# Two transformer blocks on one core: the borders between layers walked in two halves of 256 tokens

### Which function is being tuned?

```python
# first_block: two layers (MLA attention, then sliding-window attention), each
    x = layernorm(alpha * x + y, ln_mix_g[l], ln_mix_b[l])          # y: the attention's output @ w_o
    x = layernorm(alpha * x + mlp(x), ln_mlp_g[l], ln_mlp_b[l])     # relu(x @ w_up)**2 @ w_down, 4096 wide
# second_block: one layer
    h = rmsnorm(x, g[0])
    proj = h @ w_in                                                 # mLSTM, diff attention, retention, gates
    ...
    y = y @ w_out
    x = x + rmsnorm(y, g[1])
    h2 = rmsnorm(x, g[2])
    a, u = split(h2 @ w_ffn_in)
    x = x + rmsnorm((silu(a) * u) @ w_ffn_out, g[3])
```

### What does the change do?

At each of the five borders the last two chunks are walked together, so that tiles 0 and 1 are finished after half of their products and tiles 2 and 3 after the rest. Tiles 0 and 1 are transposed behind the last products, into four banks that hold two feature blocks of 256 tokens each. The next layer's first chunk is computed by halves of 256 tokens, with the products that need XH first and those that need XL later, and the transposes of tiles 2 and 3 between them. Other banks are used for the transposes, ACT and DVE write XH and XL by halves, the first passes of two loops are taken out of the loops, and at post the roots move from GpSimd to ScalarE and the gain is multiplied in on the way out of PSUM.

```diff
--- before.py
+++ after.py
...
+    def edge_bank(name, half, p):
+        phase, rounds = {"ln0": ("wo0", 2), "ln1": ("mlp0", 8), "ln2": ("wo1", 2), "pre": ("pre", 0), "post": ("wout", 2)}[name]
+        _, ra, _, n0, _, _ = BASE[phase]
+        if p < 2:
+            u = n0 + 2 * half + p
+            return C[u % 2], c_free[u % 2], u // 2
+        x = 2 * half + p - 2
+        return A[x], a_free[x], ra + rounds
...
+        def tokens_edge(c, rnd, xh, xl, name, done):
+            pe.wait_ge(lo_ready, c + 1)
+            for t, kh in ((0, 0), (1, 0), (0, 1), (1, 1), (2, 0), (3, 0), (2, 1), (3, 1)):
+                wh, wl = grid(WH[slot(c + kh)], 4, 512), grid(WL[slot(c + kh)], 4, 512)
+                if kh == 0:
+                    pe.wait_ge(a_free[t], rnd)
+                elif t == 0:
+                    pe.wait_ge(lo_ready, c + 2)
+                for j in range(4):
+                    k = 4 * kh + j
+                    m = mm3(A[t][:], xh[:, k, tok(t)], xl[:, k, tok(t)], wh[:, j, :], wl[:, j, :], k == 0, k == KD - 1)
+                if t == 3:
+                    m.then_inc(chunk_done, 1)
+                elif kh:
+                    m.then_inc(tok_done, 1)
+            for x in range(2):
+                edge_turn(name, x, done)
+        def edge_turn(name, t, done):
+            half = t // 2
+            pe.wait_ge(*done(t))
+            for k in range(KD):
+                bank, free, n = edge_bank(name, half, k // 2)
+                if t % 2 == 0 and k % 2 == 0:
+                    pe.wait_ge(free, n)
+                r = nc.tensor.transpose(bank[:, 256 * (k % 2) + P * (t % 2):256 * (k % 2) + P * (t % 2) + P], Y[:, t, tok(k)], ident[:])
+                if t % 2 and k % 2:
+                    r.then_inc(turned, 1)
+        def features_edge(c, use, name, done, apart=P):
+            wh, wl = grid(WH[slot(c)], KD, 256), grid(WL[slot(c)], KD, 256)
+            pe.wait_ge(lo_ready, c + 1)
+            for m in range(2):
+                pe.wait_ge(b_free[m], use)
+            def high(half, k, m):
+                at, cols = slice(256 * half, 256 * half + 256), slice(apart * m, apart * m + P)
+                mm(B[m][:, at], wh[:, k, cols], XH[:, k, at], k == 0, False)
+                mm(B[m][:, at], wl[:, k, cols], XH[:, k, at], False, False)
+            def low(half, k, m):
+                at, cols = slice(256 * half, 256 * half + 256), slice(apart * m, apart * m + P)
+                return mm(B[m][:, at], wh[:, k, cols], XL[:, k, at], False, k == KD - 1)
+            def lows_of_first(ks):
+                for k in ks:
+                    _, free, n = edge_bank(name, 0, k // 2)
+                    pe.wait_ge(free, n + 1)
+                    for m in range(2):
+                        low(0, k, m)
+            for k in range(KD):
+                pe.wait_ge(turned_hi, turn(name, k // 2 + 1))
+                for m in range(2):
+                    high(0, k, m)
+            lows_of_first(range(4))
+            edge_turn(name, 2, done)
+            lows_of_first(range(4, KD))
+            edge_turn(name, 3, done)
+            for m in range(2):
+                for k in range(KD):
+                    pe.wait_ge(turned_hi, turn(name, 4 + k // 2 + 1))
+                    high(1, k, m)
+                for k in range(KD):
+                    _, free, n = edge_bank(name, 1, k // 2)
+                    pe.wait_ge(free, n + 1)
+                    r = low(1, k, m)
+                r.then_inc(feat_done if m == 0 else chunk_done, 1)
...
             pe.wait_ge(b_free[0], (n + 1) // 2)
             pe.wait_ge(b_free[1], n // 2)
-        tokens_full(BASE["wo0"][0], BASE["wo0"][1], XH, XL)
...
+        tokens_half(BASE["wo0"][0], 0, BASE["wo0"][1], XH, XL)
+        tokens_edge(BASE["wo0"][0] + 2, BASE["wo0"][1] + 1, XH, XL, "ln0", normed("ln0"))
...
+            features_edge(c0, rb // 2, first, first_done)
+            up(0, (1, 2, 3))
+            down(0, 0)
+            down(0, 1)
+            with pe.Fori(1, 3) as i:
+                up(i, range(4))
+                down(i, 0)
+                down(i, 1)
+            up(3, range(4))
+            down(3, 0)
+            tokens_edge(c0 + 30, ra + 7, YH, YL, last, last_done)
...
-            r.then_inc(feat_done if m == 0 else chunk_done, 1)
+        features_edge(c0, rb // 2, "pre", pre_done, 4)
...
+            if n == 0:
+                features_edge(c, use, "post", post_done)
+                features(c + 1, slot(c + 1), XH, XL, use + 1)
...
+        def hi_half(name, half, pairs, g=None, b=None):
+            for p in pairs:
+                act.wait_ge(turned, turn(name, 4 * half + p + 1))
+                bank = edge_bank(name, half, p)[0]
+                for e in range(2):
+                    k, dst = 2 * p + e, XH[:, 2 * p + e, 256 * half:256 * half + 256]
+                    if b is not None:
+                        x = nc.scalar.activation(dst, bank[:, 256 * e:256 * e + 256], ACT.Identity, bias=vec[:, b + k:b + k + 1])
+                    else:
+                        x = copy(dst, bank[:, 256 * e:256 * e + 256], vec[:, g + k:g + k + 1])
                 x.then_inc(turned_hi, 1)
...
-        def normalize(name, t):
-            deviation(name, t)
+        def scaled(name, t):
             act.wait_ge(norm_inverse, norm(name, t + 1))
             copy(Y[:, t, :], Y[:, t, :], stat(RS + t)).then_inc(norm_scaled, 1)
-        splits(BASE["wo0"][0] + 1, 3)
-        for t in range(T):
-            normalize("ln0", t)
-        hi_transposed("ln0", XH, b=ln_b(0))
+        def norm_edge(name, n, c):
+            for t in range(2):
+                deviation(name, t)
+                scaled(name, t)
+            split(c)
+            hi_half(name, 0, (0, 1), b=ln_b(n))
+            deviation(name, 2)
+            hi_half(name, 0, (2, 3), b=ln_b(n))
+            scaled(name, 2)
+            deviation(name, 3)
+            scaled(name, 3)
+            hi_half(name, 1, range(4), b=ln_b(n))
+        splits(BASE["wo0"][0] + 1, 2)
+        norm_edge("ln0", 0, BASE["mlp0"][0])
...
+        deviation("ln3", 0)
+        then_root("pre", 0)
+        deviation("ln3", 1)
+        over_root("pre", 0)
+        then_root("pre", 1)
+        split(BASE["if"][0])
+        over_root("pre", 1)
+        hi_half("pre", 0, (0, 1), g=NG0)
+        deviation("ln3", 2)
+        hi_half("pre", 0, (2, 3), g=NG0)
+        then_root("pre", 2)
+        deviation("ln3", 3)
+        over_root("pre", 2)
+        then_root("pre", 3)
+        over_root("pre", 3)
+        hi_half("pre", 1, range(4), g=NG0)
...
+        def product_root(t):
+            product_squares(1, t)
+            act.wait_ge(s_("out_ss"), T + t + 1)
+            act.wait_ge(s_("out_half"), t + 1)
+            nc.scalar.activation(stat(RS + t), stat(SS + 4 + t), ACT.Sqrt, bias=stat(SS + t)).then_inc(s_("out_root"), 1)
+        split(c0 + 1)
+        split(c0 + 2)
+        for t in range(T):
+            product_squares(0, t)
+        split(c0 + 3)
+        product_root(0)
+        product_root(1)
+        for t in range(2):
+            then_root("post", t)
+            over_root("post", t)
+        split(c0 + 4)
+        product_root(2)
+        hi_half("post", 0, range(4), g=NG2)
+        then_root("post", 2)
+        product_root(3)
+        over_root("post", 2)
+        then_root("post", 3)
+        over_root("post", 3)
+        hi_half("post", 1, range(4), g=NG2)
...
+        def lo_half(name, half, pairs, at, op):
+            for p in pairs:
+                dve.wait_ge(turned_hi, turn(name, 4 * half + p + 1))
+                bank, free, _ = edge_bank(name, half, p)
+                for e in range(2):
+                    k, cols = 2 * p + e, slice(256 * half, 256 * half + 256)
+                    x = stt(XL[:, k, cols], bank[:, 256 * e:256 * e + 256], vec[:, at + k:at + k + 1], f32(XH[:, k, cols]),
+                            op, ALU.subtract)
                 x.then_inc(free, 1)
...
+        def root_inverse(name, t):
+            dve.wait_ge(s_(name + "_root"), t + 1)
+            nc.vector.reciprocal(stat(H_R + t), stat(H_R + t)).then_inc(s_(name + "_r"), 1)
...
-        def norm_steps(ln, n, t):
+        def norm_edge(ln, n, t, c):
             moments(ln, t)
             centred(ln, n, t)
-            if n == 3:
-                for u in ([t - 1] if 0 < t < T - 1 else [t - 1, t] if t == T - 1 else []):
-                    dve.wait_ge(s_("pre_root"), u + 1)
-                    nc.vector.reciprocal(stat(H_R + u), stat(H_R + u)).then_inc(s_("pre_r"), 1)
+            if t == 1:
+                if n == 3:
+                    root_inverse("pre", 1)
+                split(c)
+            elif t == 3 and n < 3:
+                lo_half(ln, 0, range(4), ln_b(n), ALU.add)
+                lo_half(ln, 1, range(4), ln_b(n), ALU.add)
+            elif t == 3:
+                lo_half("pre", 0, (0, 1), NG0, ALU.mult)
+                root_inverse("pre", 3)
```

(174 more changed lines are left out.)

4 lines of the change are left out of this document (1 added, 3 removed).

### Where does the old version spend its time?

The page is one execution under the profiler, slowest core; times in us unless marked ns, Lnnn a source line. Parts: engine busy times, 40 slices in busy tenths (PEclk is TensorE's granted clock), DMA queues, the critical chain, the costliest instruction groups (busy, mean ns, idle before and its releaser), DMA issues.

```text
span 2555.6 us, 29026 instructions
## 1 busy us (share of the span) xinstructions
PE 2456.4 (96%) x11544; PEld 2020.8 (79%) x11544; DVE 1108.5 (43%) x1431; ACT 880.4 (34%) x1403; POOL 131.3 (5%) x189
## 2 busy tenths in 40 slices
PE   7799999999989999998999999999999999999997
PEld 7577788887877888886888888888877787788886
DVE  3454733446565543346455322223246524333334
ACT  3232422323443332234444323332245534422222
POOL 3000200001000200000000000000000001000001
PEclk9999999999989999998999999999999999999999
DMA  5512333232211323322222222222321122232321
GB/s 160 75 55 66 116 99 99 98 98 82 91 42 52 115 97 98 98 98 66 68 80 74 95 96 82 82 83 83 103 67 50 63 87 91 84 105 85 98 98 66
DMA packets 187046, 220.05 MB, mean 86 GB/s; under 512 B 20531, under 2 KB 141568, under 8 KB 186832
## 3 DMA queue, kind: packets, MB, share of 16 engines
q1 hardware_dynamic: 183200, 206.13, 25.6%
q0 software_dynamic: 3760, 12.73, 2.3%
HBM read 213.60 MB, written 5.24 MB: 86 GB/s over the span
## 4 chain that ended last, share of the span: by engine, by line
PE 91%; DVE 5%; ACT 2%; issue 1%; POOL 1%; DMA 1%; SPq 0%; POOLq 0%; ACTq 0%; DVEq 0%
PE A L500 46%; PE B L500 42%; PE C L500 1%; DVE Y L1761 1%; DVE WL L1616 1%; DMA X<-in_x 1%; PE C L778 0%; DVE st L1749 0%; PE C L1003 0%; ACT Y L1097 0%; ACT ar L1161 0%; PE C L844 0%; PE A L550 0%; ACT WH L1094 0%; POOL st L2239 0%
## 5 line engine op out<-in xcount | busy, mean ns | idle before, releaser
L1616 DVE TENSOR_TENSOR WL<-RAW,WH 128x2048 fp32r<-128x2048 f32 (+1 forms) x197 | 450.1, 2285 | 695.5 <-ACT WH L1094 695.5
L1094 ACT ACTIVATE WH<-RAW 128x2048 fp32r<-128x2048 f32 (+1 forms) x197 | 371.0, 1883 | 668.0 <-PE A L500 602.4
L500 PE MATMUL B<-XH,WH 128*128 128x512 f32 x1360 | 539.5, 397 | 2.3 <-DVE XL L1626 2.3
L500 PE MATMUL B<-XL,WH 128*128 128x512 f32 x1360 | 532.3, 391 | 0.0
L500 PE MATMUL B<-XH,WL 128*128 128x512 f32 x1360 | 532.3, 391 | 0.0
L500 PE MATMUL A<-WH,YH 128*128 128x512 f32 x944 | 367.4, 389 | 1.6 <-DVE YL L2090 1.6
L500 PE MATMUL A<-WH,YL 128*128 128x512 f32 x944 | 367.3, 389 | 0.0
L500 PE MATMUL A<-WL,YH 128*128 128x512 f32 x944 | 367.2, 389 | 0.0
L500 PEld LDWEIGHTS B<-XH,WH 128*128 128x128 f32 x1360 | 257.5, 189 | 71.0 <-issue 15.2
L500 PEld LDWEIGHTS B<-XH,WL 128*128 128x128 f32 x1360 | 257.0, 189 | 54.4
L500 PEld LDWEIGHTS B<-XL,WH 128*128 128x128 f32 x1360 | 257.6, 189 | 52.1
(11 more groups left out here) (290 smaller groups left out, 2152.1 us busy)
## 6 DMA issues: line engine op xcount, KB each, us to landing
RAW<-in_w_in SPq DMA_DIRECT2D x33, 1024.0 KB, 5.1
RAW<-in_mlp_w_up SPq DMA_DIRECT2D x32, 1024.0 KB, 5.5
RAW<-in_mlp_w_down SPq DMA_DIRECT2D x32, 1024.0 KB, 5.0
RAW<-in_w_in SPq DMA_DIRECT2D x48, 512.0 KB, 4.5
RAW<-in_w_ffn_in SPq DMA_DIRECT2D x22, 1024.0 KB, 5.1
RAW<-in_w_ffn_out SPq DMA_DIRECT2D x10, 1024.0 KB, 5.0
RAW<-in_mla_w_o SPq DMA_DIRECT2D x4, 1024.0 KB, 5.1
RAW<-in_swa_w_q SPq DMA_DIRECT2D x4, 1024.0 KB, 5.1
```

The lines of the kernel that those rows point to most:

```text
L500: return nc.tensor.matmul(dst, l, r, start=first, stop=last)
L1094: nc.scalar.activation(WH[s][:, 0:n], RAW[s][:, 0:n], ACT.Copy).then_inc(hi_ready, 1)
L1616: tt(WL[s][:, 0:n], RAW[s][:, 0:n], f32(WH[s][:, 0:n]), ALU.subtract).then_inc(lo_ready, 1)
```

### What were the times without the change?

| what | value |
|---|---|
| time, median of 3 | 2557.93 us |
| profiled execution: its own time, and span of the trace | 2557.42 us, 2555.6 us |
| TensorE busy (matmuls) | 2456.4 us, 96% |
| VectorE busy | 1108.5 us, 43% |
| ScalarE busy | 880.4 us, 34% |
| mean granted TensorE clock | 0.981 of full speed |
| steady pace: 192 matmuls, 512 wide (four chunks), in the chain | 43.52 us |
| TensorE's waits at ln0 (249 to 268 us), ln1 (607 to 626), ln2 (803 to 822) | 3.6, 2.9, 3.6 us; granted clock 1.00, 0.92, 0.97 |
| TensorE's waits at pre (1160 to 1189), post (2155 to 2183) | 9.0, 7.8 us; granted clock 0.77, 0.76 |

### Did it help?

Change in run time: -0.3%.

The changed kernel takes 2552.03 us (median of 9 runs, 2546.45 to 2553.47), the kernel before 2558.86 us in 9 runs (2553.88 to 2562.90): a ratio of 0.997, 95% interval 0.9959 to 0.998. That is faster, by about 7 us (6.8 between the medians) where 14 were forecast. The profiled execution took 2546.45 us, with a span of 2544.6 us and a mean granted clock of 0.989 (0.981 before).

A forecast was written before the change was run, and what follows sets the result against it. TensorE was taken to bound the kernel, nearly idle only at five borders. Gains of 3 x 1.7 + 6.9 + 6.3 = 18.3 us, less about 4, save 14 us: 2543 us, range 2532 to 2553.

The forecast's parts named there:

- What was at stake: Five layer borders, where TensorE stands nearly idle: about 57 us, of which transposes take some 3.5 us per border and stay.
- Where the gain is made: First chunk ends after last product: pre 22 us instead of 28.9, post 21 instead of 27.3, layernorm 19 against 20.7.
- the chains of tiles 2 and 3: At the borders: what stays exposed once normalization of tiles 0 and 1 lies behind products; ACT paces the first half.
- What is given back: At the borders: about 4 us off the gain, for the clock and the next chunk's late split.
- the next chunk's late split: Behind the borders: a late weight split, sharing one deduction of about 4 us with the clock.
- the terms of gain: Five borders: 3 x 1.7 us at layernorm borders, 6.9 at pre and 6.3 at post, together 18.3 us.
- The clock at the layernorm borders: TensorE works in short pieces between waits; a clock falling there takes back 1 to 2 us per border.
- 1.7 us per layernorm border: Gain at each layernorm border: next first chunk ends about 19 us after the last product, against about 20.7 before.
- The strongest way to the other side: Tiles 2 and 3 wait for each other, low clock; borders lose 1 to 2 us, 2565 us; slower by over 0.2%: 0.05.

### Why was the prediction only half right?

The change took 2558.86 us to 2552.03, a ratio of 0.997 (0.9959 to 0.998), where 14 us were forecast. It walks five borders between layers in halves of 256 tokens: ln0, ln1 and ln2, each a layernorm, pre, a layernorm and an rmsnorm, and post, two rmsnorms. The main cause of what was gained is that at pre and post the long normalization of tiles 0 and 1 (the first 256 of the 512 tokens) now runs behind products: by the means of all traces these two borders gave 3.8 us each. The main cause of what was missing is a wait of 2.2 us for a late weight chunk at ln0 and another at ln2.

**What was at stake: right.** The forecast was that TensorE bounds the kernel and stands nearly idle only at the five borders. The stages outside them hardly moved: from pre's end to post's start both kernels take 896.3 us (1226.34 to 2122.63, and 1218.96 to 2115.26). Only the stretch from ln1's end to ln2's start differed, 120.84 and 118.12 us, and it ranges over 118.12 to 120.87 us in seven traces, without a pattern by order.

**Where the gain is made: right, a little too large.** The forecast put it mainly at pre and post. The next first chunk was to end 22 and 21 us after the last product. In the changed kernel it ends 23.4 us after it at pre (1168.77 to 1192.15) and 22.1 at post (2158.66 to 2180.80), where the old order took 28.7 and 27.2. So 5.3 and 5.1 us came in where 6.9 and 6.3 were forecast. The terms mis-sized were the chains of tiles 2 and 3: TensorE has finished all products of the first half with XH, the high part of the activations, and waits 4.7 us at pre and 2.9 us at post for the first XL, the low part, which VectorE writes only behind its steps for tiles 2 and 3 (from 1178.79 and 2167.02 us on). (At pre another 2.1 us pass behind the first chunk until VectorE, busy with a weight split and two memsets that the old order hid, has freed a bank; the stage as a whole still ends 5.2 us sooner.) With all three layernorm borders put back to the old order, the kernel took 2551.02 us, a ratio of 0.9969 to the kernel before: as good as the whole change with 0.997. So the gain needs only these two borders. At post the move of the roots from GpSimd to ScalarE doesn't explain it: the move alone, in the old order, shortened the stage by 0.9 us of 3.7. How much the halves would give there without the move was not measured.

**What is given back: right in kind, far too small.** This is the step that failed. The forecast set about 4 us aside for the clock and for "the next chunk's late split" together. By its own price of 1 to 2 us per border the clock alone would have been 5 to 10 us, so the late split stood in the sum at next to nothing. It took 2.2 us at ln0 and 2.2 at ln2. At ln0 and ln2 the changed order brings the first two chunks home about 2 us sooner, but ScalarE and VectorE split the second chunk only behind all halves of XH and XL; then GpSimd, as soon as the first chunk is done, adds the bias of the layernorm, and beside it VectorE's split of the third chunk takes 4.47 us instead of 2.29 and its smaller steps 2.1 to 2.9 us instead of 0.69. At ln0 TensorE wants the third chunk 73.05 us behind the stage's first product, where it was 74.99 in the old order, and its low part is done after 75.21 instead of 74.37. So TensorE waits 2.2 us for that chunk at each of the two borders, and in the profiled executions of the two kernels they end 0.6 and 0.9 us later than in the old order. With the addition left out of the changed kernel both stages fell by 2.5 and 2.6 us and the kernel took 2544.49 us (a ratio of 0.9955 to the kernel before); with the addition kept and only the second split moved forward they fell as much, and it took 2545.23 us (0.9947). The old order with the addition left out gained nothing (1.0001). The forecast added up VectorE's usual durations and had no term for what GpSimd runs in the first chunks behind a border. The same long steps stand in the trace of before (4.48 us for the split at 286.23 us), where they ended at 290.7 us, with the third chunk due at 291.3 (313.09 less two chunks of 10.88). At post a further 1.0 us goes to a late second chunk, where a table load of 1.28 us stands ahead of ScalarE's split; no run takes the load away.

The two traces account for the shortfall: the terms of gain summed to 18.3 us and 9.6 came in, and of the 8.7 between, 4.4 are the waits at ln0 and ln2, 2.8 the chains of tiles 2 and 3 at pre and post, and 1.4 what post loses again behind its first chunk (5.1 us ahead there, 3.7 at the stage's end).

**The clock at the layernorm borders: wrong in sign.** The forecast took 1 to 2 us per border off for a falling clock. With the new order's many short pieces the granted clock stays at 1.00 over all three layernorm borders, where the old order shows 0.89, 0.77 and 0.89. That is most of what the halves bring there. With the second chunk's split moved forward ln0 takes 94.82 us against 96.75, and 1.85 us of these 1.93 are the old order's slow start (45.37 us for four chunks that take 43.52 at full clock). At ln1 one execution of the old order happened to keep the clock at 1.00, and its stage took 73.02 us, no more than the 73.08 of the new order. The forecast's 1.7 us per layernorm border were about the right number, and they were this same term: its 20.7 us for the old order hold the slow start, and without it they are 18.9 beside the 19 of the new one. It then took the clock off a second time, within its 4 us, and that is what was wrong. At pre and post the clock does fall, to 0.70 and 0.68 in the four microseconds of and behind the long wait.

The Trainium skill, page "TensorE: Matmul & The Clock Gate", section "What's actually happening", says that the throttled level is the default and that activity lifts it. The trace agrees in so far as 0.50 was granted in the 4 us after the old order's idle stretches at ln1 (625 to 629 us), and 1.00 where the new order fills them; one execution of the old order kept 1.00 behind idle stretches just as long (0.91 and 1.76 us, against 0.90 and 1.77).

**The strongest way to the other side** was that tiles 2 and 3 wait for each other on alternating engines and every border loses 1 to 2 us. Two borders did end later, by 0.6 and 0.9 us, but through the third weight chunk and not through the tiles: the first chunk behind the border was home earlier everywhere.

What stays open: how the gain at pre splits between the hidden tiles and the clock. The old order took 98.73, 98.69 and 96.28 us there in three executions (the last with a faster restart), the half walk 93.56 to 94.70 in four; so between 1.6 and 5.2 us, and the 5.2 of the two profiled executions are the upper end.

### What carries over to other kernels?

Hiding work behind the last products of a stage pays by what was really long there: two norms in a row gave about 4 us at each of two borders, a single one gave only the clock, about 2 us where the old order had lost it. After such a change, look past the border at the first chunks of the next stage: whatever was in time by a microsecond there (here a weight split beside a GpSimd addition) becomes the new wait. Where two engines slowed each other, having the urgent work done before they met was as good as taking one of them away.

### What did the runs show of the hardware?

A VectorE operation on two SBUF operands grew while GpSimd added two SBUF tensors: 0.69 us became 2.12 to 2.88 us, and 2.29 us became 4.47. A VectorE step with one SBUF operand and one in PSUM did not: four of them took 1.66 us beside the addition at ln1 and 1.66 without it at ln0. The timeline of single operations behind ln0 showed waiting for whole operations. In the changed kernel GpSimd's four additions end at 282.16, 284.97, 287.80 and 290.60 us, and the four lengthened VectorE steps, begun before these moments, end 0.55, 0.55, 0.55 and 2.15 us behind them, about their usual length. GpSimd was held up as well: its first addition took 2.39 us, the next three 2.84 to 2.87, and in the kernel before one that came behind a VectorE split took 4.45.

The Trainium skill, page "SBUF — State Buffer", section "SBUF: two separate sides", calls the port pair that both engines use "an exclusive lock, not a bandwidth split", in which a VectorE operation with two SBUF inputs and a GpSimd operation that reads SBUF block each other for whole instructions. The traces agree: the lengthened steps are longer by 1.4 to 2.2 us, whether they take 0.69 or 2.29 us alone, and not by a fixed share.

The granted clock at a border was not the same in every execution of the same code: the old order's ln1 stage took 75.20, 75.18 and 75.28 us in three traces and 73.02 in a fourth, whose clock stayed at 1.00. A gain of two microseconds at one border can't be read from one pair of traces.
